# A smaller descriptor ring for Pool's DMAs, and two more weight slots that are used once

## The chip, the cores and the metric

The kernel runs on one core of one Trainium2 chip. The metric is the device time in microseconds (us) of one execution. Three timed runs of the kernel before took 1310.83, 1312.16 and 1315.89 us; the median is 1312.16 us.

## The reference

One inference step of a one-layer decoder for 288 tokens (256 of a prompt, and 8 samples of 4), in float32. In this order:

```python
x = x + concat([rwkv7(h), conv(h)]) @ w_out     # h = rms_norm(x) @ w_in
x = x + cross_attn(rms_norm(x), mem_k, mem_v, w_q, w_o)
x = x + moe(rms_norm(x), ...)                   # 32 experts, top 4
y = rms_norm(x, g_final)
```

Each expert is `down((up + 1) * gate * sigmoid(1.702 * gate))` with three matrices of 1024 x 1024 and biases; gate and up are clipped at 7. Besides `y` the step returns new RWKV states, the token shift, the last 30 inputs of the convolution for the prompt and each sample, and the prompt's memory keys and values. Of the 464 MB that the transfers move, 403 MB are the expert matrices.

## The kernel before, in words

**The front.** The work from the input to the routing is one chain across the engines, in the order of the reference: w_in (6 loads), the RWKV scan in chunks of 64 tokens, the convolution, w_out, the attention to the memory, w_o, the router. All of its matrices pass through slots of 2 MB in a tile `ring` (6 slots, each 16 KB of a partition). The loads are issued by SP in the order in which they are wanted; SP waits before each until TensorE (PE) has read what the slot held.

**Pool.** GpSimd (Pool) sends most of the small results to memory and does a few copies, all in program order. The descriptors of its transfers lie in a ring in SBUF of 16 KB of each partition, which is the default. For the convolution it issues, for each of 4 channel groups, one send of 15 KB (the prompt, L573) and one of 120 KB (the 8 samples, L574: 128 partitions x 8 samples x runs of 30 values). After these eight it waits for `prep`, and copies the 64 x 64 unit matrices into the chunk operand (L579, `filled`). PE waits for `filled` (L730) before the first matmuls of the chunks (`chunk(0)`). ACT waits for all nine of these sends (shift and convolution) much later, at L1479.

**The experts.** They are taken in 16 pairs, by `step`. A pair has six products, numbered n: gate and up of the first expert (0, 1), gate and up of the second (2, 3), down of the first and of the second (4, 5). Each product reads one 4 MB matrix as two loads of 2 MB (c = 0 and 1), in 8 steps k; `product` records all of its matmuls on L1191. The loads go in this order to 8 slots in turn: slots 0 to 5 are `ring`, 6 and 7 the first 32 KB (of a partition) of a second tile, `arena`. `place` gives the slot of a load, with load 0 in slot 2 (`FIRST_SLOT`). SP waits before each load until PE has read what the slot held (`emptied`, L100; for the first 8 loads `last_front`, L422). From the fourth double pair on a matrix comes as one load of 4 MB (`experts_whole`, L431).

**The first pair.** Its products 0 to 3 take all 8 slots, so their loads are issued while the front still runs. Product 4 goes to slots 2 and 3 again, which product 0 empties, in 8 pieces of 512 KB: each is issued as soon as PE has done the step k that read its quarter (`first_k`, L464). Before the loads of slot 6 SP issues eight small loads (`small`, L424): the final gain as a row over 128 partitions (512 KB) and over the tail's lanes (4 of 32 KB), and the biases of gate, up and down (128 KB each, on 32 partitions). Between products 0 and 1 of the first pair PE does `tail_and_load` and the gate and up biases; `step` waits there until the small loads have landed.

Of the kernel before, what the change touches and what calls it, by code (L numbers as in the profile page):

```python
# [68 lines left out]
FIRST_SLOT = 2  # L69
# [9 lines left out]
def place(odd, n, c):  # L79

    load = 12 * odd + 2 * n + c
    return (FIRST_SLOT + load) % SLOTS, load // SLOTS

# [6 lines left out]
def halves_left_out(i):  # L90
# [3 lines left out]


FREED = [sum(frees(n, c) for odd in range(2) for n in range(6) for c in range(2) if place(odd, n, c)[0] == i)
         for i in range(SLOTS)]


def emptied(odd, n, c):  # L100

    n_was, back = (n - 4) % 6, n < 4
    i, _ = place(odd, n, c)
    if frees(n_was, c):
        loads = [(o, m) for o in range(2) for m in range(6) if place(o, m, c)[0] == i]
        at = 6 * odd + n - 4
        return "slot_free", sum(frees(m, c) for o, m in loads if 6 * o + m <= at) + (0 if at >= 0 else 0)
    done = "up_done" if n_was in (1, 3) else "down_done"
    return done, (-2 if back else 0) + 1 + (n_was in (3, 5))
# [31 lines left out]
def build(nc, A, O):  # L141
    with ExitStack() as ctx:
# [26 lines left out]
        def weights(i):  # L169

            return ring[:, i * SLOT:(i + 1) * SLOT] if i < RING else arena[:, (i - RING) * SLOT:(i - RING + 1) * SLOT]

# [14 lines left out]
        eps = sb("eps", [P, 2])  # L187
# [4 lines left out]
        amax = sb("amax", [P, 9])  # L192
        asum = sb("asum", [P, 9])
# [35 lines left out]
        gf_row = arena[:, 10752:11776]  # L229
        b_gate = arena[0:NE, 11776:12800]  # L230
        b_up = arena[NE:2 * NE, 11776:12800]
        b_down = arena[0:NE, 12800:13824]
        gf_tail = arena[:, 13824:14080]
# [7 lines left out]
        one_e = part(arena, 18528, 2, CAP)[0:2 * NE]  # L241
        pick = part(arena, 20152, TT, 2, CAP)
        wpick = part(arena, 20536, TT, 2, 2, CAP)
        ye = (arena[:, 21304:21816], arena[:, 21816:22328])
# [4 lines left out]
        w_r = part(arena, 18816, KT, NE)  # L249
        b_r = arena[:, 19072:19104]  # L250
        logit = part(arena, 19104, TT, NE + TOPK)
        top8 = part(arena, 19212, TT, 8)
        others = part(arena, 19236, TT, NE + TOPK)
        dummy = arena[:, 19344:19345]
        dummy_ln = part(scratch, 13550, 1)
        sqsum = arena[:, 14336:14336 + TOK]
        mask = part(arena, 19512, TT, NE)
        comb = part(arena, 19608, TT, NE + 2)
        pos = part(arena, 19710, TT, NE + 2)
        esum = arena[:, 19847:19850]  # L260
        ntop = arena[:, 19850:19853]
        ssq = arena[:, 19853:19856]
        sqx = part(arena, 20152, KT, TT * P)
        rstd = ssq
        load = arena[:, 19856:19857]
        sq_half = arena[:, 19812:19816]
        sq_bias = arena[:, 19816:19818]
# [69 lines left out]
        slot_in = [sem(f"slot_in{i}") for i in range(SLOTS)]  # L337
        slot_free = {i: sem(f"slot_free{i}") for i in range(SLOTS) if FREED[i]}
# [25 lines left out]
        def _(sp):  # L364
# [77 lines left out]
            def experts(q, s, u, odd, first=False, last=False):  # L442
                for n, (w, p) in enumerate(MATRICES):
                    for c in range(2):
                        i, fill = place(odd, n, c)
                        if first and fill == 0:
                            sem_, val = last_front[i]
                            sp.wait_ge(S[sem_], val)
                        elif not (first and n == 4):
# [11 lines left out]
                        elif first and n == 4:  # L461
                            for k in range(4):
                                if k < 3:
                                    sp.wait_ge(S["first_k"], 3 * c + k + 1)  # L464
                                else:
                                    sp.wait_ge(slot_free[i], emptied(odd, n, c)[1])
                                sp.dma_start(weights(i)[:, k * D:(k + 1) * D], src[:, k * D:(k + 1) * D]).then_inc(S["x_in"] if k < 3 else slot_in[i], 16)
                        else:
                            sp.dma_start(weights(i), src).then_inc(slot_in[i], 16)
# [10 lines left out]
            experts(1, 1, 0, 1)  # L480
# [23 lines left out]
            sp.wait_ge(S["conv_sent"], 16 * 9)  # L504
# [36 lines left out]
        def _(pool):  # L541
# [62 lines left out]
        def _(pe):  # L604
# [569 lines left out]
            def product(out, lhs, n, u, odd, ks, fresh, done=None, swap=False, r=0, pieces=False, both=False, after=False, opening=False):  # L1174

                for k in ks:
                    i, fill = place(odd, n, k // 4)
                    landed = 16 * (fill + 1 + FRONT_FILLS[i]) - (16 * halves_left_out(i) if after and k < 4 else 0)
                    if pieces and k % 4 < 3:
                        pe.wait_ge(S[(("const_in", "shift_ld", "lora_in"), ("piece0", "piece1", "piece2"))[k // 4][k % 4]], r * 16 + (48 if k == 2 else 32))  # L1180
                    elif both and k == 0:
                        i1, fill1 = place(odd, n, 1)
                        pe.wait_ge(slot_in[i1], u * 48 + 16 * (fill1 + 1 + FRONT_FILLS[i1]))
                    elif not both and (k == 0 or k == 4) or pieces and k % 4 == 3:
                        pe.wait_ge(slot_in[i], u * 48 + landed)
                    if opening and n == 0 and k == 4:
                        pe.wait_ge(S["xe_ready"], 2)
                    if opening and n == 4 and k == 0:
# [4 lines left out]
                    if opening and n == 0 and k % 4 < 3:  # L1193
                        last.then_inc(S["first_k"], 1)
                    elif k % 4 == 3 and (k != KT - 1 or done is None):
# [77 lines left out]
            def step(r, q, s, u, odd, first=False, last=False, both=False):  # L1273
                def multiply(*args, **kinds):
                    product(*args, both=both, after=last or not isinstance(r, int), **kinds)
# [13 lines left out]
                multiply(psG, in_xe(0), 0, u, odd, range(KT), True, opening=opening)  # L1289
# [35 lines left out]
                multiply(psD, in_hT(0), 4, u, odd, half, True, opening=opening)  # L1325
# [24 lines left out]
        def _(act):  # L1350
# [128 lines left out]
            act.wait_ge(S["conv_sent"], 16 * 9)  # L1479
# [742 lines left out]
```

## Time and profile before

| | |
|---|---|
| timed runs | 1310.83, 1312.16, 1315.89 us (median 1312.16) |
| span of the profiled execution | 1309.2 us |
| its own time | not in the profile; the median of the runs is 3.0 us over the span |
| busy: PE, DVE, ACT, Pool | 97%, 32%, 15%, 1% |
| moved by the DMA queues | 464.41 MB; SP's queue 459.53, Pool's queue 3.90 |
| front, to PE's first product of an expert | 385.1 us |

A span runs from the first to the last instruction. Matmuls are pipelined and their ends are modelled, so that PE reads as busy while it has matmuls in its pipe. SP's rows are the issues of transfers; a transfer's time is given from its issue to its landing, which includes the time in which it stands behind others in the queue. In each row of a timeline stand the start, the duration, the engine, the line, the operation, what it writes and reads, the number of instructions that are merged in the row, and in brackets the idle time before it and what ended it.

### The profile page before, as it was taken

The numbers are of one execution on the slowest core, as the hardware profiler recorded it, in microseconds if no ns is written. First come the engines' busy times: TensorE is split into PE (matmuls) and PEld (weight loads), VectorE is DVE, ScalarE is ACT, GpSimd is POOL, SyncE is SP. The second block draws the span as 40 slices with busy tenths as digits, with TensorE's granted clock in tenths as the row PEclk, the third lists the DMA queues.
The fourth block names the chain that finished last, engine by engine and source line by source line (L and its number), as shares of the span: only waits on it lengthen the run. The fifth ranks groups of instructions, "written<-read, shape, count | busy, mean of one in ns | idle before, by whom it ended". The sixth has DMA issues, their size and how long they took to land.

```text
span 1309.2 us, 18733 instructions
## 1 busy us (share of the span) xinstructions
PE 1268.5 (97%) x8160; PEld 623.4 (48%) x8160; DVE 412.6 (32%) x836; ACT 192.1 (15%) x353; POOL 16.8 (1%) x38
## 2 busy tenths in 40 slices
PE   9999999999999999999999999999899999999996
PEld 7778765677763443434434343433334343443332
DVE  4987745433122122131222212122122212122122
ACT  4114322221121010000100000010000000010002
POOL 0002000000000000000000000000000000000000
PEclk9999999999999999999999999999999999999998
DMA  9335041495989999999999999999999999999995
GB/s 320 129 111 133 4 138 59 161 377 227 421 323 412 427 428 426 429 427 429 429 429 435 430 432 432 429 430 430 432 430 433 433 433 433 433 433 432 423 427 197
DMA packets 33955, 464.41 MB, mean 355 GB/s; under 512 B 7824, under 2 KB 9424, under 8 KB 13024
## 3 DMA queue, kind: packets, MB, share of 16 engines
q1 hardware_dynamic: 33056, 459.53, 84.3%
q0 software_dynamic: 832, 3.90, 0.9%
q8 instruction: 53, 0.87, 0.3%
q14 instruction: 14, 0.11, 0.0%
HBM read 458.34 MB, written 5.07 MB: 354 GB/s over the span
## 4 chain that ended last, share of the span: by engine, by line
PE 75%; DMA 22%; DVE 2%; ACT 1%; issue 0%; SPq 0%; DVEq 0%
PE ps L1191 37%; PE ps L613 25%; DMA arena<-in_w_down 10%; DMA ring<-in_w_down 9%; PE ps L1222 4%; PE ps L1267 2%; DMA ring<-in_w_gate 2%; PE ps L1218 1%; PE ps L1204 1%; PE ps L1210 1%; DVE ring L1600 0%; DMA ring<-in_w_in 0%; PE ps L1312 0%; PE ps L1255 0%; PE ps L1269 0%
## 5 line engine op out<-in xcount | busy, mean ns | idle before, releaser
L1191 PE MATMUL ps<-ring,xT 128*64 128x512 f32 x1536 | 341.7, 595 | 2.0 <-DMA ring<-in_w_gate 1.3
L613 PE MATMUL ps<-arena,ring 128*128 128x288 f32 (+3 forms) x1136 | 225.3, 366 | 1.2 <-DMA ring<-in_w_in 1.1
L1191 PEld LDWEIGHTS ps<-ring,xT 128*64 128x64 f32 x1536 | 106.2, 137 | 227.2 <-issue 217.3
L613 PEld LDWEIGHTS ps<-arena,ring 128*128 128x128 f32 (+1 forms) x1136 | 176.6, 177 | 47.5 <-issue 4.7
L1191 PE MATMUL ps<-ring,arena 128*64 128x512 f32 x768 | 171.7, 596 | 7.7 <-DMA ring<-in_w_down 7.7
L1355 ACT ACTIVATE arena<-ps 128x512 f32<-128x512 f32 (+5 forms) x136 | 76.4, 570 | 634.4 <-PE ps L1210 367.3
L1191 PE MATMUL ps<-arena,xT 128*64 128x512 f32 x512 | 114.7, 595 | 0.0
L1191 PEld LDWEIGHTS ps<-ring,arena 128*64 128x64 f32 x768 | 52.9, 137 | 108.5 <-issue 97.9
L2063 DVE TENSOR_TENSOR arena<-arena,ps 128x512 f32<-128x512 f32 x64 | 44.0, 688 | 130.2 <-PE ps L1267 117.3
L2015 DVE TENSOR_TENSOR xT<-ps,vec 128x1024 f32<-128x1024 f32 x15 | 18.4, 1225 | 177.7 <-PE ps L1222 177.7
L1191 PE MATMUL ps<-arena 128*64 128x512 f32 x256 | 61.5, 624 | 11.5 <-DMA arena<-in_w_down 11.5
L1191 PEld LDWEIGHTS ps<-arena,xT 128*64 128x64 f32 x512 | 35.3, 137 | 71.2 <-issue 68.5
L1267 PE MATMUL ps<-arena 128*128 128x512 f32 x128 | 63.7, 619 | 0.0
L1222 PE MATMUL ps<-arena 128*128 128x128 f32 x512 | 62.5, 281 | 0.0
L613 PE MATMUL ps<-ring,arena 128*32 128x256 f32 (+4 forms) x456 | 60.3, 385 | 0.8 <-ACT arena L1355 0.8
L1222 PEld LDWEIGHTS ps<-arena 128*128 128x128 f32 x512 | 59.5, 195 | 2.0 <-issue 0.2
L2073 DVE TENSOR_SCALAR xT<-ps 128x512 f32<-128x512 f32 x32 | 22.1, 691 | 121.1 <-PE ps L1204 121.1
L1549 ACT ACTIVATE xT<-xT 128x512 f32<-128x512 f32 x32 | 20.1, 629 | 238.7 <-DVE xT L2073 238.7
L1603 DVE SCALAR_TENSOR_TENSOR arena<-arena,vec 128x256 f32<-128x256 f32 x128 | 51.4, 476 | 2.5 <-ACT arena L1368 2.5
L2078 DVE TENSOR_SCALAR xT<-ps 128x512 f32<-128x512 f32 x32 | 22.0, 687 | 81.9 <-PE ps L1191 81.9
L2103 DVE COPY arena<-ps 64x512 f32<-64x512 f32 x16 | 10.9, 683 | 99.4 <-PE ps L1191 99.4
L1191 PEld LDWEIGHTS ps<-arena 128*64 128x64 f32 x256 | 18.9, 143 | 47.6 <-issue 47.6
(227 smaller groups left out, 771.9 us busy)
## 6 DMA issues: line engine op xcount, KB each, us to landing
ring<-in_w_up SPq DMA_DIRECT2D x18, 4096.0 KB, 29.5
ring<-in_w_up SPq DMA_DIRECT2D x28, 2048.0 KB, 21.9
ring<-in_w_down SPq DMA_DIRECT2D x14, 4096.0 KB, 30.8
ring<-in_w_gate SPq DMA_DIRECT2D x9, 4096.0 KB, 30.2
arena<-in_w_gate SPq DMA_DIRECT2D x9, 4096.0 KB, 29.2
ring<-in_w_down SPq DMA_DIRECT2D x16, 2048.0 KB, 20.1
ring<-in_w_gate SPq DMA_DIRECT2D x14, 2048.0 KB, 21.4
arena<-in_w_gate SPq DMA_DIRECT2D x14, 2048.0 KB, 24.9
```

What stands on the lines that cost most here:

```text
L613: return nc.tensor.matmul(out, lhsT, rhs, start=start, stop=stop)
L1191: last = nc.tensor.matmul(out[AT[h ^ swap], :], lhs(k), part(weights(i), 0, 4, D)[:, k % 4, h * 512:(h + 1) * 512], start=(fresh and k == ...
L1204: last = nc.tensor.matmul(out[AT[h], :], one_e[o, p, :], b[:, h * 512:(h + 1) * 512], start=(out is psU), stop=(out is psG), skip_group_ch ...
L1222: last = nc.tensor.matmul(to[:, k * P:(k + 1) * P], h_tok[:, j, k * P:(k + 1) * P], pick[:, j, :, :], start=False, stop=(j == 1), skip_gro ...
L1267: last = nc.tensor.matmul(out, gT[:, h, j * P:(j + 1) * P], ye[h], start=True, stop=not biased, skip_group_check=True)
L1355: return a.activation(out, in_, ACT.Copy, scale=scale)
L1549: nc.scalar.activation(sig, gmin, ACT.Sigmoid, scale=1.702).then_inc(S["sig_ready"], 1)
L1603: return v.scalar_tensor_tensor(out, x, s, y, o0, o1)
L2015: nc.vector.tensor_tensor(xe.rearrange("p k a c -> p k (a c)"), psX.rearrange("p (k t) -> p k t", k=KT), g_moe.unsqueeze(2).broadcast_to([ ...
L2063: nc.vector.tensor_tensor(y[:, j, at], y[:, j, at], (psY, psX)[j][:, at], ALU.add).then_inc(S["y_added"], 1)
L2073: nc.vector.tensor_scalar(gmin, psG, 7.0, None, ALU.min).then_inc(S["g_ready"], 1)
L2078: link(nc.vector.tensor_scalar(ug, psU, 7.0, -7.0, ALU.min, ALU.max))
```

## The change

Pool's descriptor ring is given 1 KB of a partition in place of 16 KB. `arena` grows by the 15 KB and a little more: small buffers of the routing move from it, and from tiles of their own, into parts of `const` that are no longer read. At the end of `arena` two more slots of 2 MB are laid (numbers 8 and 9, from `SPARE` on).

The first expert's gate matrix (product 0 of the first pair) is loaded into slots 8 and 9, once, as soon as the last matmuls on the cached keys are done (`sk_ps` 4). `place` counts from slot 0. So product 1 of the first pair goes to slots 2 and 3, product 2 to 4 and 5, product 3 to 6 and 7, product 4 to 0 and 1, and product 5 to 2 and 3 again, and it is now product 5 whose loads are cut into pieces, which follow the steps of product 1.

The gains and the bias of down now lie where slot 8 is, so their six loads move behind the first pair: `small_later`, among the loads of the second pair, after product 3 of the first pair is done. The loads of the gate and up biases stay where they are.

Each of Pool's four 120 KB sends is cut into two, of four samples each.

```diff
-FIRST_SLOT = 2
+ONCE = 2
...
-    return (FIRST_SLOT + load) % SLOTS, load // SLOTS
+    return load % SLOTS, load // SLOTS
+
+
+def place_first(n, c):
+
+    load = 2 * n + c
+    return (SLOTS + load, 0) if load < ONCE else place(0, n, c)
...
+        SPARE = 27096 - ONCE * SLOT
...
-        arena = sb("arena", [P, 23224])
+        arena = sb("arena", [P, 27096])
...
-            last_front = [("wo_ps", 4), ("wo_ps", 8)] + [("sv_ps", n + 1) for n in range(4)] + [("sv_ps", 4), ("o_out", XH)]
+            last_front = [("wo_ps", 4), ("wo_ps", 8)] + [("sv_ps", n + 1) for n in range(4)] + [("sv_ps", 4), ("o_out", XH)] + [("sk_ps", 4)] * ONCE
 
             def small():
+                for dst, name in ((b_gate, "b_gate"), (b_up, "b_up")):
+                    sp.dma_start(dst, A[name]).then_inc(S["ext_ld"], 16)
+
+            def small_later():
+                sp.wait_ge(S["up_done"], 2)
+                sp.dma_start(b_down, A["b_down"]).then_inc(S["ext_ld"], 16)
                 sp.dma_start(gf_row, A["g_final_row"].broadcast_to([P, D])).then_inc(S["ext_ld"], 16)
                 for d in range(4):
                     sp.dma_start(gf_tail[TAIL * d:TAIL * (d + 1)], A["g_final_row"][:, 256 * d:256 * (d + 1)].broadcast_to([TAIL, 256])).then_inc(S["ext_ld"], 16)
-                for dst, name in ((b_gate, "b_gate"), (b_up, "b_up"), (b_down, "b_down")):
-                    sp.dma_start(dst, A[name]).then_inc(S["ext_ld"], 16)
...
-            def experts(q, s, u, odd, first=False, last=False):
+            def experts(q, s, u, odd, first=False, second=False, last=False):
                 for n, (w, p) in enumerate(MATRICES):
+                    if second and n == 2:
+                        small_later()
                     for c in range(2):
-                        i, fill = place(odd, n, c)
-                        if first and fill == 0:
+                        i, fill = place_first(n, c) if first else place(odd, n, c)
+                        if first and n < 5:
...
-                        elif first and n == 4:
+                        elif first and n == 5:
                             for k in range(4):
                                 if k < 3:
                                     sp.wait_ge(S["first_k"], 3 * c + k + 1)
+                                elif c == 0:
+                                    sp.wait_ge(slot_free[i], emptied(odd, n, c)[1])
                                 else:
-                                    sp.wait_ge(slot_free[i], emptied(odd, n, c)[1])
+                                    sp.wait_ge(S["up_done"], 1)
...
-                pool.dma_start(O["conv"][:, c, 1:, :],
-                               ext[:, c, TAPS - 1 + SEQ:].rearrange("p (b t) -> p b t", b=NB)[:, :, NT:]).then_inc(S["conv_sent"], 16)
+                for b in range(0, NB, NB // 2):
+                    pool.dma_start(O["conv"][:, c, 1 + b:1 + b + NB // 2, :],
+                                   ext[:, c, TAPS - 1 + SEQ:].rearrange("p (b t) -> p b t", b=NB)[:, b:b + NB // 2, NT:]).then_inc(S["conv_sent"], 16)
...
-                    if opening and n == 0 and k % 4 < 3:
+                    if opening and n == 1 and k % 4 < 3:
                         last.then_inc(S["first_k"], 1)
...
-                    pe.wait_ge(S["ext_ld"], 64 + 16 * 8)
+                    pe.wait_ge(S["ext_ld"], 64 + 16 * 2)
...
-    nc = bacc.Bacc("TRN2", target_bir_lowering=False, num_devices=1)
+    nc = bacc.Bacc("TRN2", target_bir_lowering=False, num_devices=1, dynamic_dma_scratch_size=1024)
```

## Rows read from the trace of the kernel before

**Rows 1.** The page: the span, and the chain that ended last.

```profile
span 1309.2 us, 18733 instructions
...
PE 75%; DMA 22%; DVE 2%; ACT 1%; issue 0%; SPq 0%; DVEq 0%
```

**Rows 2.** Windows: stretch, length, busy PE, PEld, DVE, ACT, POOL, clock, DMA share, GB/s.

```profile
385.00:700.00 315.00, 315.00 (x1640) 120.47 (x1641) 71.87 (x139) 29.58 (x48) 0.00 (x0) 1.00 1.00 421
700.00:1290.00 590.00, 568.91 (x2906) 217.33 (x2904) 122.50 (x224) 51.48 (x84) 0.00 (x0) 0.99 1.00 429
```

**Rows 3.** Waits of SP over the span: total us, times, longest us.

```profile
SPq L440 <- PE ps L1191: 499.8, 54, 13.1
```

**Rows 4.** Timeline of POOL, 90 to 260 us: first and last 120 KB send, the copy.

```profile
115.05 0.90 POOL L574 DMA_DIRECT2D out_conv<-arena  x1
...
119.36 0.91 POOL L574 DMA_DIRECT2D out_conv<-arena  x1
125.13 1.26 POOL L579 COPY arena<-const 128x1280 f32<-128x1280 f32 x1 [4.87 <-DVE ring L1600]
```

**Rows 5.** Timeline of PE, 108 to 146 us: last matmuls before the chunks, first chunk.

```profile
125.06 2.42 PE L613 MATMUL ps<-arena,const 128*128 128x320 f32 x8 [0.92 <-DVE ring L1600]
127.41 1.96 PE L613 MATMUL ps<-arena,ring 64*64 64x128 f32 x32
```

**Rows 6.** Tile out_conv: the 15 KB send issued at 114.51.

```profile
DMA to landing us min/median/max: 1.7/1.7/1.7
```

**Rows 7.** Tile out_conv: the 120 KB send issued at 115.05.

```profile
DMA to landing us min/median/max: 5.6/5.6/5.6
```

**Rows 8.** Tile out_conv: the last 120 KB send, issued at 119.36.

```profile
DMA to landing us min/median/max: 15.2/15.2/15.2
```

**Rows 9.** Windows of 143 to 160 us.

```profile
143.00:150.00 7.00, 5.07 (x214) 4.36 (x209) 3.00 (x7) 3.25 (x13) 1.32 (x1) 1.00 0.01 2
150.00:160.00 10.00, 9.87 (x222) 6.52 (x223) 6.49 (x15) 2.34 (x5) 0.00 (x0) 0.83 0.01 3
```

**Rows 10.** Windows around the small loads and PE's first expert products.

```profile
358.00:366.00 8.00, 8.00 (x40) 5.81 (x39) 1.83 (x4) 0.88 (x2) 0.00 (x0) 1.00 1.05 276
...
382.00:388.00 6.00, 6.00 (x40) 4.08 (x41) 2.71 (x9) 0.00 (x0) 0.00 (x0) 0.95 0.31 98
388.00:404.00 16.00, 16.00 (x94) 5.69 (x92) 3.01 (x6) 2.30 (x3) 0.00 (x0) 1.00 0.99 367
404.00:440.00 36.00, 36.00 (x204) 15.50 (x202) 6.57 (x14) 4.65 (x8) 0.00 (x0) 1.00 1.01 429
```

**Rows 11.** Timeline of SP, 320 to 425 us: w_o, the pieces, two later loads.

```profile
320.32 2.05 SPq L378 DMA_DIRECT2D ring<-in_w_o  x2
...
386.26 6.42 SPq L467 DMA_DIRECT2D ring<-in_w_down  x8
...
405.09 5.88 SPq L469 DMA_DIRECT2D arena<-in_w_gate  x2
```

**Rows 12.** Tile in_w_o: both loads, from issue to landing.

```profile
DMA to landing us min/median/max: 15.1/16.7/18.3
```

**Rows 13.** Tile in_w_up: the eighth expert load, issued at 370.77.

```profile
DMA to landing us min/median/max: 14.5/14.5/14.5
```

**Rows 14.** Tile in_w_down: the last of the eight pieces, issued at 392.26.

```profile
DMA to landing us min/median/max: 7.9/7.9/7.9
```

**Rows 15.** Tile in_w_down: the 2 MB load issued at 398.23.

```profile
DMA to landing us min/median/max: 7.4/7.4/7.4
```

**Rows 16.** Tile in_w_gate: the 2 MB load issued at 405.09.

```profile
DMA to landing us min/median/max: 11.5/11.5/11.5
```

**Rows 17.** Tile in_w_gate: the 2 MB load issued at 422.11.

```profile
DMA to landing us min/median/max: 14.1/14.1/14.1
```

**Rows 18.** Timeline of PE, 384 to 412 us: product 0 and product 1 of the first pair.

```profile
385.14 7.09 PE L1191 MATMUL ps<-ring,xT 128*64 128x512 f32 x32
...
394.53 7.09 PE L1191 MATMUL ps<-ring,xT 128*64 128x512 f32 x32
```

More of the change, by code:

```diff
@@ L93, in halves_left_out @@
     return (PAIRS // 2 - 1 - WHOLE) * sum(per_pair) + per_pair[0]
+LATER_FILLS = [f - (i < ONCE) for i, f in enumerate(FRONT_FILLS)]
 FREED = [sum(frees(n, c) for odd in range(2) for n in range(6) for c in range(2) if place(odd, n, c)[0] == i)
          for i in range(SLOTS)]
+UNFREED = [sum(frees(load // 2, load % 2) for load in range(ONCE) if load == i) for i in range(SLOTS)]
 def emptied(odd, n, c):
@@ L106, in emptied @@
         at = 6 * odd + n - 4
-        return "slot_free", sum(frees(m, c) for o, m in loads if 6 * o + m <= at) + (0 if at >= 0 else 0)
+        return "slot_free", sum(frees(m, c) for o, m in loads if 6 * o + m <= at) - UNFREED[i]
     done = "up_done" if n_was in (1, 3) else "down_done"
@@ L169, in weights @@
         def weights(i):
-            return ring[:, i * SLOT:(i + 1) * SLOT] if i < RING else arena[:, (i - RING) * SLOT:(i - RING + 1) * SLOT]
+            if i < RING:
+                return ring[:, i * SLOT:(i + 1) * SLOT]
+            at = (i - RING) * SLOT if i < SLOTS else SPARE + (i - SLOTS) * SLOT
+            return arena[:, at:at + SLOT]
         def whole_slot(i):
@@ L191, in build @@
         shift_out = sb("shift_out", [P, RW, 1 + NB])
-        amax = sb("amax", [P, 9])
-        asum = sb("asum", [P, 9])
+        amax = const[:, 1230:1239]
+        asum = const[:, 1240:1249]
         hT = part(arena, 0, KT, TOK)
@@ L248, in build @@
         y_out = (after_x[:, 2048:3072], after_x[:, 0:1024])
[L249 to L254, printed above, removed]
+        w_r = part(arena, 18528, KT, NE)
+        b_r = const[:, 640:672]
+        logit = part(const, 672, TT, NE + TOPK)
+        top8 = part(const, 780, TT, 8)
+        others = part(const, 804, TT, NE + TOPK)
+        dummy = eps[:, 2:3]
         dummy_ln = part(scratch, 13550, 1)
         sqsum = arena[:, 14336:14336 + TOK]
[L257 to L263, printed above, removed]
+        mask = part(const, 912, TT, NE)
+        comb = part(const, 1008, TT, NE + 2)
+        pos = part(const, 1110, TT, NE + 2)
+        esum = const[:, 1212:1215]
+        ntop = const[:, 1215:1218]
+        ssq = const[:, 1218:1221]
+        sqx = part(arena, 10752, KT, TOK)
         rstd = ssq
-        load = arena[:, 19856:19857]
-        sq_half = arena[:, 19812:19816]
-        sq_bias = arena[:, 19816:19818]
+        load = const[:, 1221:1222]
+        sq_half = const[:, 1222:1226]
+        sq_bias = const[:, 1226:1228]
         load_i = sb("load_i", [P, 1], I32)
@@ L479, in _ @@
             experts(0, 0, 0, 0, first=True)
-            experts(1, 1, 0, 1)
+            experts(1, 1, 0, 1, second=True)
             with sp.Fori(1, WHOLE) as t:
@@ L1176, in product @@
                 for k in ks:
-                    i, fill = place(odd, n, k // 4)
-                    landed = 16 * (fill + 1 + FRONT_FILLS[i]) - (16 * halves_left_out(i) if after and k < 4 else 0)
+                    i, fill = place_first(n, k // 4) if opening else place(odd, n, k // 4)
+                    landed = 48 if i >= SLOTS else 16 * (fill + 1 + LATER_FILLS[i]) - (16 * halves_left_out(i) if after and k < 4 else 0)
                     if pieces and k % 4 < 3:
@@ L1192, in product @@
                                                 start=(fresh and k == 0), stop=(k == KT - 1), skip_group_check=True)
-                    if opening and n == 0 and k % 4 < 3:
+                    if opening and n == 1 and k % 4 < 3:
                         last.then_inc(S["first_k"], 1)
-                    elif k % 4 == 3 and (k != KT - 1 or done is None):
+                    elif i < SLOTS and k % 4 == 3 and (k != KT - 1 or done is None):
                         last.then_inc(slot_free[i], 1)
@@ L1274, in multiply @@
                 def multiply(*args, **kinds):
-                    product(*args, both=both, after=last or not isinstance(r, int), **kinds)
+                    product(*args, both=both, after=last or not isinstance(r, int), opening=opening, **kinds)
                 def in_xe(p):
@@ L1324, in step @@
                 pe.wait_ge(S["hT_ready"], 2 * s + 1)
-                multiply(psD, in_hT(0), 4, u, odd, half, True, opening=opening)
+                multiply(psD, in_hT(0), 4, u, odd, half, True)
                 pe.wait_ge(S["hid_ready"], 2 * s + 2)
```

37 lines of the change are left out of this document (20 added, 17 removed).

## The prediction

> **What bounds the kernel now.** I read the windows of the late stages first. From 385 to 1290 us the DMA share is 1.00 at 421 to 429 GB/s; PE has no idle time up to 700 us and 21 us of it after (590.00 less 568.91) [rows 2]. So the expert stage ends when the last of its loads has landed: PE catches up with the loads and then waits for them. SP's waits say the same from the other side: SP waits for PE to empty a slot, 54 times at L440, while the queue still has work [rows 3]. A load of 2 MB takes 2.097 MB / 429 GB/s = 4.89 us in this stream. What can still move the end is the time at which the stream starts to run without a gap, and the bytes behind that point. The chain of waits, 75% PE and 22% DMA [rows 1], does not show this by itself: it follows PE wherever PE is not waiting.
>
> Up to 385 us it is another kernel: a chain PE, DVE, ACT, Pool in which the DMAs mostly wait for PE. A delay in that chain moves everything behind it by the same amount, since the loads are released by PE's progress.
>
> The change touches both: the windows between 358 and 440 us, and the front where Pool issues its sends.
>
> **Pool's sends.** Before, Pool issues its four 120 KB sends from 115.05 to 120.27 without waiting for any [rows 4]; the last lands at 119.36 + 15.2 = 134.6 [rows 4, 8]. So Pool runs 14 us ahead of the landings, and all of its descriptors lie in the ring together. Behind the sends in its program is the copy for `filled`, at 125.13, held by DVE and done at 126.4; PE starts the first chunk at 127.41, right behind the matmuls of 125.06 [rows 4, 5]. Pool has thus some 5 us of slack before the copy, and PE 1 us.
>
> After, the ring is a sixteenth. How many sends fit is shown by no row. If a half and the next half don't fit together, Pool stands in front of each half until the one before has landed and its place is free, and `filled` stands behind all eight halves. That makes seven waits in a row, each as long as one half from issue to landing; call it c. The last half is issued at 115.05 + 7c, takes about 0.7 us to issue (0.90 for a whole one), and the copy 1.26: PE can start at 117.0 + 7c, which is 7c - 10.4 us late. Below c = 1.5 us nothing is lost.
>
> Bounds for c: the 15 KB send, with 8 runs of 120 bytes for each of the 16 DMA engines, lands 1.7 us after issue [rows 6]; the whole 120 KB send, with 64 runs, 5.6 us after [rows 7]. A half has 32 runs. The ends give 1.5 and 28.8 us of delay. I take the middle of both rows, c = 3.7: 7 x 3.7 - 10.4 = 15.5 us. The 2 MB load of w_mv runs beside it, which lengthens the first of them, so I don't go lower.
>
> What is late next: PE does its instructions in order, so the chunks, the inverse and all of the front behind it come 15.5 us later. ACT's wait for the sends (L1479) is far behind and no longer matters. Behind a stall PE's clock falls too: with PE busy 5.07 of 7 us the next 10 us have a granted clock of 0.83 [rows 9]. That is up to 1.7 us of work lost there; a longer stall in front of work that also waits for DVE costs about as much: between 0 and 2, I take 1.0.
>
> [...] No run here shows the size of a descriptor; the sum above needs only that two halves don't fit.
>
> **The loads before the first pair.** Now the 4 MB of product 0 go to slots of their own, behind w_o. Before, w_o's second load is issued at 322.05 (the second issue of its row) and lands at 322.05 + 18.3 = 340.4 [rows 11, 12]; eight expert loads and the small ones follow, and the last lands at 370.77 + 14.5 = 385.3 [rows 13]. PE starts product 0 at 385.14 [rows 18]. The DMAs are thus busy up to PE's start already; the requests for product 0 go out some 7 us earlier, but into a full queue, and nothing lands sooner. What the two slots add is 2 x 4.89 us of loads that need no slot emptied.
>
> The small loads cost 8 x (429 - 276) / 429 = 2.9 us of lost rate, and 1.05 MB at full rate, 2.4 us [rows 10]: 5.3 in all. Six of the eight move: 0.79 MB (1.8 us), and of the lost rate I give a third to each bias, so one third: 2.8 us move, 2.5 stay. Whichever way this is split it is paid later.
>
> So the stream now runs to 340.4 + 10 x 4.89 + 2.5 = 391.8.
>
> **The refill.** Before, product 0 starts at 385.14 and the first piece is requested at 386.26, 1.12 us later; the last of the eight lands at 392.26 + 7.9 = 400.2, 13.9 us after the first request [rows 11, 14, 18]. After, emptying slots 8 and 9 frees nothing: the first piece follows product 1, at 394.53 + 1.12 = 395.7, and the eighth lands at 409.6. So the runway is 6.5 us longer (391.8 against 385.3) and the refill starts 9.4 us later (394.53 against 385.14).
>
> But those 8 pieces are loads 11 and 12 of the stream, where they were 9 and 10. Before, load 13 (issued at 405.09) landed at 405.09 + 11.5 = 416.6, 16.4 after the last piece [rows 16]: three loads' worth is 14.7, so its stream had gaps. After, load 13 is released at the same 405.09, and lands at 409.6 + 4.89 = 414.5: 9.4 us after its issue, more than the 7.4 of a load that stood behind nothing [rows 15]. So 2.1 us are won here. Four loads on, at 409.6 + 4 x 4.89 = 429.2, come the six small ones, 2.8 us; load 17 lands at 436.9. Before it landed at 422.11 + 14.1 = 436.2 [rows 17]. From there on both streams have no gap [rows 2, 10]: 0.7 us later. Taken by bounds: all six small loads at full rate (1.8) gives -0.3, with the whole lost rate (4.7) gives +2.6, less what then stays out of the runway, which I don't count.
>
> **Layout.** The buffers that move into `const` and the sends' count of 13 cost no instruction. Nothing in the rows gives them a price; I take 0.
>
> **Sum.** 15.5 + 1.0 + 0.7 = 17.2 us on the span of 1309.2: 1326.4. The median of the runs, 1312.16, is 3.0 over that span, so the time is 1329.4.
>
> **Rivals.**
> - *Room comes back piece by piece.* Pool may write on as the DMA engines take descriptors, not only when a send has landed. Then the sends are as dense as before and the last lands near 134.6, issued one flight earlier: 134.6 - 3.7 = 130.9, PE at 130.9 + 0.7 + 1.26 = 132.9, 5.5 late. With 0.7 and little lost clock: 1318.5. For it: by rows 7 and 8 the DMAs are what is slow, not Pool. [...] No row here shows it either way.
> - *The ring costs nothing.* Pool's slack of 5 us covers it, or the ring holds more than I think. Left is the refill: 1312.9.
> - *Faster: the gap closes.* The transfers lose 6 x (429 - 98) / 429 = 4.6 us in 382 to 388 and 16 x (429 - 367) / 429 = 2.3 in 388 to 404 [rows 10]. If the runway reaches the first refill, all 6.9 are won: 1305.3, with Pool at no cost. It decides at the request for the first piece: at 391.8 less 3 us of lead, that is 389. Against it: product 1 starts at 394.53, behind `tail_and_load` and the biases, and can't start before product 0 is done at 392.2.
> - *Slower still:* c near the whole send's 5.6, by w_mv and by waiting for more than one send: up to 1342.
>
> **How the numbers follow.** Pool waits for landings: 0.60, own range 1320 to 1342, the middle 1329.4. Piece by piece: 0.15, 1318.5. Nothing: 0.17, 1312.9. Faster: 0.05. Over 1342: 0.03. A difference of under 0.5%, 6.6 us, can't be told from none here. So faster is 0.05; same 0.17 and half of the piece-by-piece case, 0.25; slower 0.70. The range of 1312 to 1342 takes in the cases without a wait down to their middle and leaves some 0.17 out.
>
> **What would show it.** Pool's timeline: idle time before each half at L574, or issues that last microseconds, and the copy for `filled` near 142 us; the first chunk near 143; product 0 of the first pair near 401 to 402. The windows in front of product 1 show a gap of some 8 us in the transfers, from product 0's start plus 6.7, then no gap. The prediction is wrong if Pool issues its sends back to back, or if the gap is shorter than before.

## The result, and the profile after

The changed kernel takes **1333.51 us** (median of four runs, 1330.56 to 1336.24). The kernel before took 1311.49 in the same series: a ratio of **1.0173, 95% interval 1.0142 to 1.0204**, 22 us slower. The forecast was 1329.4, in 1312 to 1342.

The profiled execution took 1333.07 us, 1.8 over its span. Line numbers move: the sends are L597 (15 KB) and L599 (halves, 60 KB), the copy for `filled` is L604, the front's matmuls are L638, `product` is L1216.

The page's span, chain and one group of its fifth part. The chain has now an "issue" and a Pool share, and PE waits 19.6 us for Pool's copy:

```profile
span 1331.3 us, 18747 instructions
...
PE 75%; DMA 19%; issue 3%; POOL 1%; DVE 1%; ACT 1%; SPq 0%; DVEq 0%; POOLq 0%
...
L638 PE MATMUL ps<-arena,ring 128*128 128x288 f32 (+3 forms) x1136 | 227.3, 370 | 20.3 <-POOL arena L604 19.6
```

Pool's timeline, beside [rows 4]; in brackets is Pool's idle time in front of a row:

```profile
113.85 0.55 POOL L597 DMA_DIRECT2D out_conv<-arena  x1 [0.31 <-POOL PCs L592]
114.38 0.76 POOL L599 DMA_DIRECT2D out_conv<-arena  x1
119.03 0.77 POOL L599 DMA_DIRECT2D out_conv<-arena  x1 [3.89 <-issue]
119.79 0.55 POOL L597 DMA_DIRECT2D out_conv<-arena  x1
126.59 0.75 POOL L599 DMA_DIRECT2D out_conv<-arena  x1 [6.24 <-issue]
129.85 0.76 POOL L599 DMA_DIRECT2D out_conv<-arena  x1 [2.51 <-issue]
...
144.35 0.75 POOL L599 DMA_DIRECT2D out_conv<-arena  x1 [3.01 <-issue]
145.10 1.26 POOL L604 COPY arena<-const 128x1280 f32<-128x1280 f32 x1
```

Pool stands in front of seven of the eight halves (three are left out here), 23.0 us in all, and the copy comes after the last. In the longest of these waits the 2 MB load of w_mv is in SP's queue: it is issued at 116.6, and lands 9.3 us later.

PE's timeline, beside [rows 5] and [rows 18]:

```profile
146.42 3.68 PE L638 MATMUL ps<-arena,ring 64*64 64x128 f32 x32 [19.60 <-POOL arena L604]
...
399.41 3.84 PE L1247 MATMUL ps<-arena 128*128 128x128 f32 x32
403.18 7.09 PE L1216 MATMUL ps<-arena,xT 128*64 128x512 f32 x32
...
412.58 10.52 PE L1216 MATMUL ps<-ring,xT 128*64 128x512 f32 x48
```

The first chunk starts 19.0 us later than before, product 0 18.0 later, product 1 18.1 later.

Windows of after: first those around the stall, beside [rows 9], then those from product 0 on, beside [rows 10], then the late stages, beside [rows 2]:

```profile
132.00:152.00 20.00, 5.58 (x72) 5.58 (x74) 1.45 (x3) 0.00 (x0) 4.83 (x6) 0.50 0.08 14
152.00:172.00 20.00, 18.62 (x537) 17.44 (x534) 14.56 (x34) 7.00 (x21) 1.32 (x1) 0.99 0.01 3
...
406.00:418.00 12.00, 12.00 (x76) 4.40 (x74) 0.94 (x3) 2.30 (x3) 0.00 (x0) 1.00 0.55 205
418.00:424.00 6.00, 6.00 (x33) 2.41 (x30) 2.08 (x3) 0.28 (x1) 0.00 (x0) 1.00 0.97 350
...
405.00:720.00 315.00, 314.65 (x1640) 120.38 (x1638) 70.21 (x135) 29.63 (x48) 0.00 (x0) 1.00 0.99 416
720.00:1310.00 590.00, 569.23 (x2886) 217.54 (x2884) 122.57 (x224) 51.16 (x84) 0.00 (x0) 0.99 1.00 430
```

From 132 to 152 the granted clock is 0.50; from 152 it is 0.99. Behind product 0 the transfers run dry: 12 x (429 - 205) / 429 = 6.3 us, and 1.1 in the next window. From 458 us to the last load next to nothing is won back or lost (0.3 us): the late stages read as before, 20 us later.

SP's issues from product 0 on, beside [rows 11]. The pieces follow product 1 by 1.12 us:

```profile
413.70 6.34 SPq L489 DMA_DIRECT2D ring<-in_w_down  x8
423.14 5.88 SPq L493 DMA_DIRECT2D ring<-in_w_gate  x2
```

The tenth load, issued at 390.40, and the last piece, issued at 419.70 (beside [rows 13, 14]), from issue to landing:

```profile
DMA to landing us min/median/max: 21.4/21.4/21.4
...
DMA to landing us min/median/max: 8.4/8.4/8.4
```

The ten loads have thus landed at 411.8, the pieces at 428.1. Load 17 lands at 457.05, where before it was at 436.2 [rows 17]: 20.8 later, and the loads behind it are 20.8 to 21.3 later.

### The profile page after: what moved, and what is told of

The parts are those of the page before. It is cut to its first block, busy times and chain, and to the rows that moved or that the text cites. A ratio compares the mean times of both kernels' runs of the same rounds, so it can differ in the third digit from the quotient of the medians.

```text
span 1331.3 us, 18747 instructions
## 1 busy us (share of the span) xinstructions
PE 1272.4 (96%) x8160; PEld 625.5 (47%) x8160; DVE 413.0 (31%) x836; ACT 192.5 (14%) x353; POOL 19.3 (1%) x42
## 4 chain that ended last, share of the span: by engine, by line
PE 75%; DMA 19%; issue 3%; POOL 1%; DVE 1%; ACT 1%; SPq 0%; DVEq 0%; POOLq 0%
PE ps L1216 39%; PE ps L638 24%; DMA ring<-in_w_down 16%; PE ps L1247 4%; PE ps L1292 3%; DMA ring<-in_w_gate 2%; PE ps L1229 1%; PE ps L1243 1%; PE ps L1235 1%; POOL out_conv L599 0%; PE ps L1337 0%; PE ps L1280 0%; PE ps L1294 0%; DMA vec<-in_vec 0%; DVE xT L1628 0%
## 5 line engine op out<-in xcount | busy, mean ns | idle before, releaser
L1216 PE MATMUL ps<-ring,xT 128*64 128x512 f32 x1504 | 338.7, 600 | 4.3 <-DMA ring<-in_w_gate 4.1
L638 PE MATMUL ps<-arena,ring 128*128 128x288 f32 (+3 forms) x1136 | 227.3, 370 | 20.3 <-POOL arena L604 19.6
L638 PEld LDWEIGHTS ps<-arena,ring 128*128 128x128 f32 (+1 forms) x1136 | 178.2, 179 | 66.9 <-POOL arena L604 20.1
L1216 PEld LDWEIGHTS ps<-ring,xT 128*64 128x64 f32 x1504 | 105.2, 138 | 221.0 <-issue 217.1
L1216 PE MATMUL ps<-ring,arena 128*64 128x512 f32 x768 | 178.3, 611 | 16.6 <-DMA ring<-in_w_down 16.6
L1216 PE MATMUL ps<-arena,xT 128*64 128x512 f32 x544 | 120.5, 595 | 0.2
L1216 PEld LDWEIGHTS ps<-ring,arena 128*64 128x64 f32 x768 | 54.6, 139 | 121.2 <-issue 109.3
L1216 PEld LDWEIGHTS ps<-arena,xT 128*64 128x64 f32 x544 | 37.6, 137 | 81.5 <-issue 76.9
L638 PE MATMUL ps<-ring,arena 128*32 128x256 f32 (+4 forms) x456 | 59.1, 382 | 0.8 <-ACT arena L1380 0.8
L2098 DVE TENSOR_SCALAR xT<-ps 128x512 f32<-128x512 f32 x32 | 22.1, 692 | 121.1 <-PE ps L1229 121.1
L1216 PE MATMUL ps<-arena 128*64 128x512 f32 x256 | 56.6, 595 | 0.0
L2081 DVE TENSOR_TENSOR arena<-arena,ps 128x256 f32<-128x256 f32 x16 | 6.7, 422 | 107.2 <-PE ps L1280 92.9
```

Of the source, the lines that this page charges most:

```text
L638: return nc.tensor.matmul(out, lhsT, rhs, start=start, stop=stop)
L1216: last = nc.tensor.matmul(out[AT[h ^ swap], :], lhs(k), part(weights(i), 0, 4, D)[:, k % 4, h * 512:(h + 1) * 512], start=(fresh and k == ...
L2098: nc.vector.tensor_scalar(gmin, psG, 7.0, None, ALU.min).then_inc(S["g_ready"], 1)
```

## The experiments

Each ratio is against the kernel before, timed on the same chip in between.

**The ring alone.** The kernel before, with the smaller ring and the halves:

```diff
+                for b in range(0, NB, NB // 2):
...
+    nc = bacc.Bacc("TRN2", target_bir_lowering=False, num_devices=1, dynamic_dma_scratch_size=1024)
```

Expected: 

> The kernel before with only Pool's ring of 1 KB and the 120 KB sends cut in two; slots and small loads are as before. Theory (Pool stands before each half until the one before has landed, and the copy for the first chunk stands behind all eight): PE idle 19 to 20 us before the first chunk, as after the change; first expert product near 403 us; time 18 to 20 us over before, so 1330, ratio 1.014. Rival (most of the loss comes from the loads: the later refill and the small loads that moved): PE idle under 6 us there, time under 1319.

Measured: 1329.7 us, ratio 1.0152 (1.0137 to 1.0168). PE's row of the first chunk (lines of this kernel):

```profile
146.58 3.68 PE L614 MATMUL ps<-arena,ring 64*64 64x128 f32 x32 [17.57 <-POOL arena L580]
```

The idle time is there without the two slots, at 17.6 us, where I expected 19 to 20. So the stall comes with the smaller ring and the halves; the next run takes the two apart.

**The halves alone.** The same, with the ring left at 16 KB:

```diff
...
+                for b in range(0, NB, NB // 2):
...
```

Expected: 

> The kernel before with its 16 KB ring, and only the 120 KB sends cut in two. Theory: Pool issues all twelve without waiting, the last ends near 122 us, the copy is still held by DVE at 125; no change, 1311.5 within 3 us. Rival (twelve sends cost Pool or the DMAs by their number): idle time of Pool before its sends, PE idle over 2 us at the first chunk, time 1315 or more.

Measured: 1309.48 us, ratio 0.9996 (0.9983 to 1.0009). Pool issues all twelve sends from 114.00 to 122.1 without a wait, and its copy is held by DVE, as before:

```profile
124.62 1.26 POOL L580 COPY arena<-const 128x1280 f32<-128x1280 f32 x1 [2.50 <-DVE ring L1601]
```

Cutting the sends costs nothing that these runs can show, so the stall is the ring's.

**The copy first.** The changed kernel, with the copy moved up on Pool:

```diff
+            pool.wait_ge(S["prep"], 1)
+            tell("filled", g.tensor_copy(...))
             for c in range(CT):
                 pool.dma_start(O["conv"][:, c, 0, :], ...)
...
-            pool.wait_ge(S["prep"], 1)
-            tell("filled", g.tensor_copy(...))
```

Expected: 

> The changed kernel, with Pool's copy of the unit matrices issued before the convolution's sends, nothing else moved. Theory: no stall of PE at the first chunk (idle under 1 us), although Pool still waits before each half; left are the refill and the small loads that moved, 2 to 4 us, so 1312 to 1316, ratio 1.000 to 1.004, first product at 385 us. Rival 1 (Pool's waits reach PE in another way, by the second copy or by ACT's wait for the sends): a new idle time of PE or ACT between 140 and 240 us, time 1318 or more. Rival 2 (the two more slots win time once Pool is out of the way): under 1308.

Measured: 1314.99 us, ratio 1.0039 (1.0025 to 1.0052). Pool's timeline, first, second and last half, and its next copy:

```profile
127.03 1.25 POOL L597 COPY arena<-const 128x1280 f32<-128x1280 f32 x1 [10.97 <-DVE ring L1625]
...
128.77 0.76 POOL L604 DMA_DIRECT2D out_conv<-arena  x1
132.02 0.77 POOL L604 DMA_DIRECT2D out_conv<-arena  x1 [2.50 <-issue]
...
154.67 0.75 POOL L604 DMA_DIRECT2D out_conv<-arena  x1 [3.20 <-issue]
155.41 0.41 POOL L608 COPY ring<-arena 128x256 f32<-128x256 f32 x1
```

All seven waits are still there, but only the copy at 155.41 is behind them, and nobody waits for it: PE starts the first chunk at 129.28 without idle time. Some 18 of the 22 us go. The sends start here after w_mv has landed (at 127.0), and then one takes (154.67 - 128.77) / 7 = **3.70 us**, where after it was (144.35 - 114.38) / 7 = 4.28.

**Ring and copy first, old slots.** The kernel of the first experiment with the copy moved up in the same way.

Expected: 

> The kernel before with Pool's ring of 1 KB and the sends in halves, and Pool's copy for `filled` moved ahead of the sends; slots, refill and small loads as before. My theory: Pool still stands in front of each half until the one before has landed, 2 to 4 us each time and 6 beside the load of w_mv, but nothing that PE wants is behind it: the first chunk at 127 to 129, product 0 of the first pair at 383 to 386, refill as before, so 1308 to 1312 us, ratio 0.998 to 1.002; the 4 to 5 us that the changed kernel still loses with the copy first are then all of the two slots, the refill behind product 1 and the small loads. Rival, that the waits themselves delay something else (the shift's send, ACT's wait for the sends, the copy for QS): 1314 to 1316, ratio about 1.004, and the slots cost nothing.

Measured: 1309.74 us, ratio 1.0001 (0.9987 to 1.0015). The small ring costs nothing that these runs can show where no one waits behind it. So the 1.0039 above is the price of the slots, the later refill and the small loads, together with the buffers that moved.

**A slightly larger ring.** The changed kernel with 1088 bytes.

```diff
-    nc = bacc.Bacc("TRN2", target_bir_lowering=False, num_devices=1, dynamic_dma_scratch_size=1024)
+    nc = bacc.Bacc("TRN2", target_bir_lowering=False, num_devices=1, dynamic_dma_scratch_size=1088)
```

Expected: 

> The changed kernel with a ring of 1088 bytes in place of 1024, nothing else. Theory (a half takes 33 places of 16 bytes, room comes back when a whole send has landed): 1088 bytes hold two halves, so two are in flight and about half of the waits fall together: PE idle at the first chunk 7 to 11 us in place of 19.6, time 8 to 12 us below that of the changed kernel, 1322 to 1326. Rival (Pool waits for each send for another reason than room, or room is counted otherwise): PE idle 18 to 20 us, time as of the changed kernel, 1333.

Measured: 1326.8 us, ratio 1.0125 (1.0109 to 1.014). PE waits 13.0 us, not 7 to 11. Pool's timeline:

```profile
128.32 1.50 POOL L599 DMA_DIRECT2D out_conv<-arena  x2 [6.50 <-issue]
133.00 0.55 POOL L597 DMA_DIRECT2D out_conv<-arena  x1 [3.17 <-issue]
133.54 0.75 POOL L599 DMA_DIRECT2D out_conv<-arena  x1
136.54 0.76 POOL L599 DMA_DIRECT2D out_conv<-arena  x1 [2.25 <-issue]
```

Two halves go out together (x2), which never happened with 1024 bytes. But then even a 15 KB send waits, at 133.00. So two halves fit in 1088 bytes and not in 1024: a half takes more than 512 and at most 544 bytes of the ring. The theory's 33 places of 16 bytes make 528, which lies between; that was my estimate, and no run shows the size of a place.

**Quarters.** The changed kernel, ring of 1 KB, each 120 KB send cut in four:

```diff
-                for b in range(0, NB, NB // 2):
+                for b in range(0, NB, NB // 4):
```

Expected: 

> The changed kernel with each 120 KB send cut into four in place of two, ring 1 KB. [...] The sends are then bound by the transfers and not by the round trip of each: the last of the before kernel's sends landed at 134.6, the last quarter here is issued some three quarters' flight earlier, at 129 to 133, and the copy for `filled` ends at 131 to 135: PE idle before the first chunk 4 to 8 us in place of 19.6, 1318 to 1323 us, ratio 1.006 to 1.010. Rival: each send waits for the one before it whatever its size; then there are 15 waits of some 2 us, at least as long as the 30 us measured for seven, idle 19 or more, ratio 1.017 or more.

Measured: 1330.83 us, ratio 1.0157 (1.0133 to 1.0181): theory and rival both missed. Pool's timeline:

```profile
126.08 2.15 POOL L599 DMA_DIRECT2D out_conv<-arena  x3 [5.28 <-issue]
128.23 0.55 POOL L597 DMA_DIRECT2D out_conv<-arena  x1
130.87 2.13 POOL L599 DMA_DIRECT2D out_conv<-arena  x3 [2.09 <-issue]
```

The sends go in groups, with five waits in all (2.00, 5.28, 2.09, 2.07 and 1.86), not fifteen. What ends a wait is the point. The first quarter of the group at 126.08, and the group's last sends at 127.51 and 128.23, take from issue to landing:

```profile
DMA to landing us min/median/max: 2.1/2.1/2.1
...
DMA to landing us min/median/max: 2.3/2.3/2.4
```

The oldest landed at 128.1 and would have made room for another quarter; Pool went on at 130.87, 0.36 us after the last had landed, at 128.23 + 2.28. So it doesn't wait for the oldest send, as I had thought, but until nothing is in flight. My reading of the whole is this: the ring is filled from its start; when the next send doesn't fit any more, Pool waits for everything, and starts again.

**A ring of 2 KB**, on the kernel of the first experiment, to test that rule.

```diff
-    nc = bacc.Bacc("TRN2", target_bir_lowering=False, num_devices=1, dynamic_dma_scratch_size=1024)
+    nc = bacc.Bacc("TRN2", target_bir_lowering=False, num_devices=1, dynamic_dma_scratch_size=2048)
```

Expected: 

> The kernel before with the sends in halves and a ring of 2 KB in place of 16 KB; nothing else. From the runs with 1024 and 1088 bytes and with quarters I have a rule: the ring is filled from its start until the next send doesn't fit any more, and Pool then waits until everything that it has issued has landed, 0.3 us more, and starts again. [...] The first wait ends some 0.3 us behind the landing of a half issued at 116.4, beside the load of w_mv, at 121 to 126; the second at 129 to 133; the copy for `filled` ends at 132 to 136, PE is idle before the first chunk 4 to 8 us, 1315 to 1319 us, ratio 1.003 to 1.007. Rival: Pool waits in front of each half until the one before has landed, whatever the ring's size below that of all sends: seven waits, idle 17 to 19, ratio 1.015. Rival: places come free send by send: then Pool waits only for the oldest, idle 2 to 5 us, and no wait ends at the last landing of its group.

Measured: 1318.31 us, ratio 1.0049 (1.003 to 1.0068). Pool's timeline:

```profile
116.81 0.75 POOL L575 DMA_DIRECT2D out_conv<-arena  x1
126.02 0.76 POOL L575 DMA_DIRECT2D out_conv<-arena  x1 [8.46 <-issue]
126.77 0.55 POOL L573 DMA_DIRECT2D out_conv<-arena  x1
127.31 1.49 POOL L575 DMA_DIRECT2D out_conv<-arena  x2
128.79 0.55 POOL L573 DMA_DIRECT2D out_conv<-arena  x1
133.09 1.50 POOL L575 DMA_DIRECT2D out_conv<-arena  x2 [3.75 <-issue]
134.59 1.26 POOL L580 COPY arena<-const 128x1280 f32<-128x1280 f32 x1
```

Two waits, where the rule puts them with the sizes given below: in front of the second half of the second 120 KB send (126.02) and of the first half of the fourth (133.09). PE's idle time is 8.7 us, a little over the 4 to 8 expected, because the first wait has nearly all of w_mv's load in it (116.99 to 126.9 us).

The rule's sums in one view. What went together, and what didn't, bounds the room; PE's idle time follows from Pool's waits:

| ring | sends | waits of Pool | their sum, us | PE idle, us |
|---|---|---|---|---|
| 1024 | halves (after) | 7 | 23.0 | 19.6 |
| 1024 | halves (ring alone) | 7 | 21.0 | 17.6 |
| 1088 | halves | 5 | 16.5 | 13.0 |
| 2048 | halves | 2 | 12.2 | 8.7 |
| 1024 | quarters | 5 | 13.3 | 15.2 |

In the rows with halves PE's idle time is the sum of the waits less 3.4 or 3.5 us, which is the slack that Pool had (in the run with the halves alone, 2.50 us in front of the copy, and 1.0 between the copy's end at 125.88 and the first chunk at 126.90). The quarters add 16 x 0.71 - 8 x 0.76 = 5.3 us of issue, and 13.3 + 5.3 - 15.2 is 3.4 again. What a send takes of the ring is an estimate from the two runs with 1024 and 1088 bytes: over 512 and up to 544 bytes for a half, and, if it goes by the number of runs (512 in a half, 256 in a quarter, 128 in a 15 KB send and in the shift's), over 256 and up to 272 for a quarter, over 128 and up to 136 for the other two. With any sizes in these ranges the rule gives in front of which send each of the 26 waits in the table stands. What frees the room, no such size says. That was read from the quarters; in the traces of these five kernels every one of the 26 waits ends 0.30 to 0.38 us after the last landing of what Pool had issued before it.

**The last matrix in the extra slots.** The copy first, and product 5's matrix in slots 8 and 9 in place of product 0's. Products 0 to 4 keep the slots of before, so the pieces are product 4's and follow product 0 (SP's waits for slots, which change with it, are left out here):

```diff
 def place_first(n, c):
-    load = 2 * n + c
-    return (SLOTS + load, 0) if load < ONCE else place(0, n, c)
+    if n == 5:
+        return SLOTS + c, 0
+    i = (2 + 2 * n + c) % SLOTS
+    return i, int(i < ONCE or n == 4)
...
-                    if second and n == 2:
+                    if second and n == 4:
                         small_later()
...
-                for n, (w, p) in enumerate(MATRICES):
+                for n in (0, 1, 2, 3, 5, 4) if first else range(6):
```

Expected: 

> The changed kernel with Pool's copy for `filled` ahead of the sends, and with the LAST matrix of the first pair (product 5, down of the second expert) in the two extra slots in place of the first one. Products 0 to 4 keep the slots that they had before the change, so the first pieces are product 4's, follow product 0's steps again, and are requested at about 386, while the two extra loads run on from 385 to about 392. The six small loads are issued ahead of product 4 of the second pair. My theory: the order of use of the slots, not their number, made the refill late; with this order the transfers have no gap between 382 and 417, where the kernel before lost 6.9 us of transfer time; less the small loads that cost some 1 to 2 us more in the stream than ahead of it: 1304 to 1307 us, ratio 0.994 to 0.998. Rival A, that the gap is not what limits the end (PE's clock or its releases later take the gain): 1310 to 1312, ratio 1.000. Rival B, that the two loads, now queued ahead of the pieces, delay products 1 to 4 by their 9.8 us: product 4 or 5 starts later than before, 1315 or more.

Measured: 1307.68 us, ratio 0.9984 (0.9971 to 0.9997), a little outside the range of my theory. Windows of this kernel, beside [rows 10]:

```profile
382.00:388.00 6.00, 6.00 (x37) 5.24 (x38) 1.74 (x6) 1.17 (x2) 0.00 (x0) 0.75 0.99 421
388.00:404.00 16.00, 16.00 (x94) 5.70 (x92) 2.74 (x11) 2.30 (x3) 0.00 (x0) 1.00 0.99 377
```

The gap around product 0's start is closed, 421 GB/s for 98, and against the copy-first kernel with product 0 in the extra slots 7 us are won. Against before only 2: the loads land 8.0 us earlier at 438 us, 4.9 at 451, and 2.6 from 473 on (the next expectation has them there from 450 on).

**The gains last.** The same, with the small loads taken out of the second pair:

```diff
             experts(1, 1, 0, 1, second=True)
+            b_down_later()
...
             experts(PAIRS - 1, PAIRS - 1, PAIRS // 2 - 1, 1, last=True)
+            gains_later()
```

Expected: 

> The kernel with the last matrix of the first pair in the two extra slots and the copy ahead of the sends, in which the six small loads no longer stand in the second pair: the bias of down is loaded behind the second pair, the five loads of the final gains behind the very last expert load (they are read some 7 us after it lands). In the run with them in the second pair the expert loads landed 8.0 us earlier than before the change up to 438 us, and only 2.6 earlier from 450 on: 2.5 us of the small loads themselves, and 2.9 us in which SP stood in front of them for the end of the first pair, and the queue ran empty. My theory: both come back, less 0.5 to 1 us for the bias: loads 6.5 to 7.5 us earlier than before the change to the end, 1301 to 1304 us, ratio 0.993 to 0.996. Rival: with the loads that far ahead PE, which has only some 20 us of idle time behind 700 us, or the emptying of slots becomes the bound and the gain is gone by the end: 1306 to 1308, as with them in the second pair.

Measured: 1307.79 us, ratio 0.9981 (0.9969 to 0.9993), no faster than the one above. Product 0 and SP's issues, and a window behind them:

```profile
383.09 7.09 PE L1222 MATMUL ps<-ring,xT 128*64 128x512 f32 x32
...
420.06 4.50 SPq L497 DMA_DIRECT2D ring<-in_w_up  x2
439.55 3.76 SPq L497 DMA_DIRECT2D ring<-in_w_down  x2
```

```profile
438.00:447.00 9.00, 9.00 (x48) 2.82 (x46) 2.29 (x4) 0.00 (x0) 0.00 (x0) 1.00 0.75 291
```

Product 0, and the issue of the same two loads (down of the second pair's first expert), in the kernel above:

```profile
386.87 7.09 PE L1220 MATMUL ps<-ring,xT 128*64 128x512 f32 x32
...
443.34 3.78 SPq L497 DMA_DIRECT2D ring<-in_w_down  x2
```

My reading of the loss at 439 fell: without the small loads SP still issues nothing until 439.55, and the transfers lose 9 x (429 - 291) / 429 = 2.9 us. With loads that far ahead every slot is full, and SP waits for PE to empty one, 15.0 us before this load. It goes out 56.5 us after product 0's start in both kernels (439.55 - 383.09, and 443.34 - 386.87), with the small loads in front of it or not: there they went out while SP had to wait for this slot anyway. Counted from each kernel's own product 0, the loads' lead on those of before is the same too: 9.8 and 9.7 us at first (load 17), and from some 475 us on 4.3 with the small loads, 4.5 without.

The profiled execution spans 1303.4, 5.8 us less than before's. The last load of it lands 5.7 us earlier, of which 2.1 are a front that was faster (product 0 at 383.09 for 385.14) and 3.6 are the lead; in the kernel with halves alone, too, product 0 starts 2.2 us earlier than before, so the front moves by that much by itself. Over twelve runs, of which the profiled one (1305.22) is the second fastest, the median gains 2.9.

## Why the prediction was right, and where its sizes were off

**What bounds the kernel: right.** A delay in the front came through whole: what load 17 was late, the loads behind it are late to the end.

**Pool's sends: right in mechanism and count, 3.5 us short in size.** "Seven waits in a row, each as long as one half from issue to landing" is what the timeline shows, and the ring alone gives it. c was 4.28 us, not 3.7. The middle of two rows was the right value for a step without that load (3.70 with the copy first), in part by luck: a half lands there 3.1 us after its issue in the mean of those seven, and the rest of a step is the 0.3 us until Pool goes on and, in three of the seven, a 15 KB send that it also waits for. What I had named but not priced is w_mv's load: the two steps beside it took 4.65 and 7.56 us, the other five 3.55 in the mean. That is (4.65 + 7.56) - 2 x 3.55 = 5.1 us. And the cause was a little off: Pool waits not for the half in front alone but for all that is in flight, the 15 KB sends too. With halves in 1 KB the two are nearly the same. That two halves don't fit in 1 KB no row of before showed. The runs did: Pool waits in front of seven of the eight halves with 1024 bytes and in front of none with 16 KB; with 1088 two go out together.

**Lost clock: not settled; in this pair of executions the sign was the other way.** Half the clock is there behind the stall, until 152 us: the first chunk takes 3.68 us for 1.96. But product 0 starts 18.0 us later and the chunk 19.0. Before, PE had a stretch at a clock of 0.67 right in front of product 0, which after doesn't have (this row is of before, and the 32 matmuls there take 4.98 us, 3.84 after):

```profile
380.00:384.00 4.00, 4.00 (x27) 3.77 (x25) 1.14 (x5) 1.65 (x3) 0.00 (x0) 0.67 0.76 324
```

I priced the new dip and not one that an execution may have or lack. With the ring alone the sign is as forecast: the first chunk is 19.2 us later than before, product 0 20.4:

```profile
405.57 7.09 PE L1192 MATMUL ps<-ring,xT 128*64 128x512 f32 x32
```

From the first chunk to product 0 the six profiled kernels without a stall take 255.7 to 260.1 us (257.6 in the mean), the five with one 256.8 to 260.4 (258.8). The difference of 1.2 is near the 1.0 of the forecast, but each group spreads over more than 3 us, so these runs neither show the term nor refute it.

**The refill and the small loads: the steps right, the sum 2.1 us short.** Product 1 starts 9.40 us after product 0, and the first piece is requested 1.12 later, as worked out. The runway ends 8.6 us after product 0's start, not 6.7; the gap is 7.4 us in place of "some 8". Relative to product 0 the eighth piece lands 0.4 us later than worked out, one of the loads behind it takes 0.7 more (5.55 for 4.89), and the six small loads cost 3.85 in place of 2.8: with the load between they take 13.63 from 443.42 to 457.05, less two loads of 4.89. That makes +2.8 at load 17 where I had +0.7. The three other kernels with product 0 in these slots agree: counted from their own product 0, load 17 is 2.5 to 3.2 us later than before, and 0.1 to 0.2 in the three that have only the smaller ring and the halves, or the copy first as well. The experiments put the price of the slots, refill and small loads at 5 us (1.0039, and 1.0001 without them; 2.5 to 7.5 by the two intervals), of which the trace shows these 2.8.

**Sum.** Stall +19.0, front -1.0, refill and small loads +2.8, drift of the loads +0.3, the end +1.0: 22.1 us of span, 1309.2 to 1331.3. At the end after has a stretch at a clock of 0.83 (1240 to 1250 us) that before lacks; the same 16 matmuls, after and before:

```profile
1244.42 5.35 PE L1216 MATMUL ps<-ring,arena 128*64 128x512 f32 x16 [2.71 <-DMA ring<-in_w_down]
...
1223.48 3.65 PE L1191 MATMUL ps<-ring,arena 128*64 128x512 f32 x16 [2.72 <-DMA ring<-in_w_down]
```

Behind them PE waits for no load any more up to its last product, so that these 1.7 us are not won back. The span was forecast 4.9 us short, the time 4.1: the forecast adds 3.0 us to the span, and the median of the runs is 2.2 over the profiled span. That, and the front's 1.0 the other way, made the miss smaller by luck.

**The rivals.** *Room comes back piece by piece*: fell, by the group in the run with quarters, where the oldest send had landed at 128.1 and Pool went on at 130.87. *The ring costs nothing*: fell; ring alone 1.0152. *The gap closes*: fell for this order, and its condition was well put. The first request must come before the runway ends (by how much was an estimate of 3 us; a 2 MB load behind nothing lands 7.4 us after its issue [rows 15], 2.5 more than its 4.89); with product 0 in the extra slots it can't, with product 5 there it does; but of the 6.9 us that it put on the gap only some 2 show in the time: the lead that is won there shrinks again where SP waits for slots. *Over 1342*: not reached.

## What to carry to other kernels

A descriptor ring is a buffer with a full state (seven waits of Pool with 1 KB, 23.0 us in all, and none with 16 KB): look what stands behind the sends in the issuing engine's program, and move what others wait for ahead of them; here that takes 18 of 22 us back and costs no memory. Slots that are used once help with the work that is wanted last (1307.68 us with product 5's matrix in them, 1314.99 with product 0's): if they are given to the first product, nothing is refilled while it is computed. Price a chain of round trips beside the large load that runs with it, not alone: in the two steps beside w_mv a half landed 4.3 and 6.5 us after its issue, in the others 2.9 to 3.5.

## What was not expected of the hardware

- Pool went on behind a send that didn't fit only when all that it had issued had landed: each of the 26 waits in the five kernels of the table ended 0.30 to 0.38 us after the last landing. 64 bytes more of ring (1088 for 1024) took 6.5 us of Pool's waits away (16.5 for 23.0): two halves then went out together.
- A 60 KB send of 120-byte runs landed 2.6 to 4.3 us after its issue in the kernels with a ring of 1 to 2 KB, 6.5 to 8.8 where the 2 MB load of w_mv ran beside it. The load suffers too: w_mv took 14.7 us beside the dense sends of before, 9.3 beside those of after, 7.9 with none beside it (copy first).
- Two extra slots at full use bought a lead of the loads of some 9.7 us, counted from the kernel's own product 0, of which some 4 lasted: with more lead all slots are full, and the transfers wait for PE.
